# Moving the probability scaling, the reciprocal and the weight splits within the slots of an attention pipeline

## The edit

On ScalarE the scaling of step `s` moves from the end of slot `s` to slot `s + 1`, behind that slot's exponential and filler evictions and ahead of the rounding of the transposed probabilities. The weight split of a filled slot and the spreading of the keys move ahead of the GLA work of the slot. On VectorE the reciprocal of step `s` moves to slot `s + 1`, behind that slot's maximum, and the weight split moves from the end of the slot after a filled one into the filled slot itself, ahead of the GLA's gating and normalisation.

```diff
--- before.py
+++ after.py
@@ -807,6 +807,11 @@
                                              scale=GLA_DK ** -0.5).then_inc(gq_out, 1)
                     else:
                         nc.scalar.activation(arena[:, T_GK + n, :], bank[:, fill_bank(f), :], ACT.Copy).then_inc(gk_out, 1)
+                if 1 <= sl <= NS:
+                    s = sl - 1
+                    act.wait_ge(rinv_ready, s + 1)
+                    nc.scalar.activation(probs[steps[s][1]], probs[steps[s][1]], ACT.Copy,
+                                         scale=rinv[:, s:s + 1]).then_inc(probs_ready, 1)
                 if 2 <= sl < NS + 2:
                     s = sl - 2
                     act.wait_ge(pt_ready, s + 1)
@@ -828,6 +833,10 @@
                 if sl == 9:
                     act.wait_ge(a_dve, 5)
                     nc.scalar.activation(ga, gb, ACT.Exp, scale=-1.0 / TAU).then_inc(a_act, 1)
+                if sl in FILLED:
+                    split(v + 4, second=(second_in[0], 32) if v + 4 == U_GATE + 2 else None)
+                if sl - 1 in FILLED and FILLERS[FILLED[sl - 1]][0] == "k":
+                    spread_keys(FILLERS[FILLED[sl - 1]][1])
                 for g in gla_slots.get(sl, ()):
                     kind, n = gla_steps[g]
                     if kind == "kst":
@@ -853,14 +862,6 @@
                     if kind == "ms":
                         act.wait_ge(gms_ready, n + 1)
                         nc.scalar.activation(msq[:, n, :], gbank(g), ACT.Copy).then_inc(ms_out, 1)
-                if sl < NS:
-                    act.wait_ge(rinv_ready, sl + 1)
-                    nc.scalar.activation(probs[qb], probs[qb], ACT.Copy,
-                                         scale=rinv[:, sl:sl + 1]).then_inc(probs_ready, 1)
-                if sl in FILLED:
-                    split(v + 4, second=(second_in[0], 32) if v + 4 == U_GATE + 2 else None)
-                if sl - 1 in FILLED and FILLERS[FILLED[sl - 1]][0] == "k":
-                    spread_keys(FILLERS[FILLED[sl - 1]][1])
                 if sl == NS + 4:
                     act.wait_ge(ms_out, GLA_H)
                     nc.scalar.activation(msq, msq, ACT.Ln, scale=4.0, bias=eps_t[:, :]).then_inc(gla_act, 1)
@@ -1262,9 +1263,10 @@
                     dve.wait_ge(scores_ready, sl + 1)
                     V.tensor_reduce(neg_max[:, sl:sl + 1], bank[:, B_S[sl % 2], 0:kend], AX.X, ALU.max,
                                     negate=True).then_inc(max_ready, 1)
-                if sl < NS:
-                    dve.wait_ge(exp_done, sl + 1)
-                    V.reciprocal(rinv[:, sl:sl + 1], rowsum[:, sl:sl + 1]).then_inc(rinv_ready, 1)
+                if 1 <= sl <= NS:
+                    s = sl - 1
+                    dve.wait_ge(exp_done, s + 1)
+                    V.reciprocal(rinv[:, s:s + 1], rowsum[:, s:s + 1]).then_inc(rinv_ready, 1)
                 if sl in FILLED:
                     f = FILLED[sl]
                     kind, n = FILLERS[f]
@@ -1317,6 +1319,8 @@
                     dve.wait_ge(a_act, 6)
                     dve.wait_ge(a_dve, 6)
                     V.tensor_tensor(kin, kin, ga, ALU.mult).then_inc(a_dve, 1)
+                if sl in FILLED:
+                    split(U_FILL + FILLED[sl] + 4)
                 if sl in gated_slots:
                     n = gated_slots[sl]
                     dve.wait_ge(gr_ready, n + 1)
@@ -1330,8 +1334,6 @@
                         V.tensor_scalar(arena[:, T_OG[n], :], gbank(g), gn[:, n:n + 1], None, ALU.mult).then_inc(on_ready, 1)
                         dve.wait_ge(sq_hi_out, n + 1)
                         V.tensor_tensor(sq_lo, msq[:, n, :], sq_hi.bitcast(F32), ALU.subtract).then_inc(sq_lo_out, 1)
-                if sl - 1 in FILLED:
-                    split(U_FILL + FILLED[sl - 1] + 4)
             for n in range(GLA_H + 1):
                 if n < GLA_H:
                     tile = arena[:, T_OG[n], :]
```

## The program it belongs to

```python
def forgetting_attention(q, k, v, log_f):          # 8 heads of 64, blocks of 128 queries
    ...
        s = jnp.einsum('bqhd,bkhd->bhqk', qf[:, q0:kend], kf[:, :kend]) * scale
        s = jnp.where(mask, s + bias, -jnp.inf)
        p = jax.nn.softmax(s, axis=-1)
        outs.append(jnp.einsum('bhqk,bkhd->bqhd', p.astype(v.dtype), v[:, :kend]))

def hybrid_mixer(u, ...):
    z = u @ w_in
    ...
    y = jax.nn.sigmoid(gate_fox) * (o_fox @ w_branch_fox) + jax.nn.sigmoid(gate_gla) * (o_gla @ w_branch_gla)
    return y @ w_out
```

## The kernel as it stood

| | |
|---|---|
| time, median of 3 runs | 1108.43 us (1108.35 to 1109.27) |
| the profiled execution's own time | 1108.43 us |
| its span in the profile | 1106.7 us |
| TensorE matmul busy | 1091.3 us (99%) |
| VectorE busy | 578.8 us (52%) |
| ScalarE busy | 455.8 us (41%) |
| TensorE's share of the chain that ended last | 93% |

### Profiler output for the unedited kernel

One profiled execution on the slowest core, in us unless ns is written; L12 is line 12 of the kernel. 1 busy time (PEld: TensorE's weight loads), 2 busy tenths in 40 slices (PEclk: granted clock), 3 DMA queues, 4 the chain that ended last, 5 costly groups with the idle time before them and its releaser, 6 DMA issues.

```text
span 1106.7 us, 14939 instructions
## 1 busy us (share of the span) xinstructions
PE 1091.3 (99%) x5910; PEld 941.7 (85%) x5910; DVE 578.8 (52%) x703; ACT 455.8 (41%) x661; POOL 55.2 (5%) x83
## 2 busy tenths in 40 slices
PE   7999999999999999999999999999999999999997
PEld 5888888888888888888888888889899999998886
DVE  5544343443333755457665333447788778753334
ACT  6222222232223574657674222335454544542222
POOL 2000000000000200000000000014500000000001
PEclk9999999999999999999999999999999999999999
DMA  9533333323332255232124335315424324243311
GB/s 298 163 109 92 97 95 95 95 95 100 101 103 61 84 164 136 75 76 77 39 58 119 101 96 179 96 57 171 152 77 131 99 77 153 77 148 125 103 44 76
DMA packets 133331, 118.81 MB, mean 107 GB/s; under 512 B 6416, under 2 KB 119072, under 8 KB 133280
## 3 DMA queue, kind: packets, MB, share of 16 engines
q1 hardware_dynamic: 131104, 113.38, 33.5%
q10 hardware_dynamic: 1456, 2.10, 0.9%
q0 software_dynamic: 720, 2.62, 0.6%
HBM read 109.70 MB, written 6.29 MB: 105 GB/s over the span
## 4 chain that ended last, share of the span: by engine, by line
PE 93%; DVE 3%; ACT 2%; issue 1%; POOL 0%; DMA 0%; ACTq 0%; SPq 0%; DVEq 0%; POOLq 0%
PE bank L1403 24%; PE bank L1393 13%; PE bank L1394 13%; PE bank L1395 13%; PE bank L1523 5%; PE bank L1522 5%; PE bank L1521 5%; PE bank L1635 1%; PE bank L1636 1%; PE bank L1637 1%; PE bank L1458 1%; PE bank L1459 1%; PE bank L1460 1%; PE bank L1731 1%; PE bank L1741 1%
## 5 line engine op out<-in xcount | busy, mean ns | idle before, releaser
L916 DVE TENSOR_TENSOR w_lo<-raw,w_hi 128x1024 fp32r<-128x1024 f32 x130 | 166.0, 1278 | 208.2 <-ACT w_hi L503 208.1
L1393 PE MATMUL bank<-u_hi,w_hi 128*128 128x512 f32 x600 | 235.9, 393 | 0.2 <-issue 0.2
L1395 PE MATMUL bank<-u_hi,w_lo 128*128 128x512 f32 x600 | 233.8, 390 | 0.0
L1394 PE MATMUL bank<-u_lo,w_hi 128*128 128x512 f32 x600 | 233.6, 389 | 0.0
L503 ACT ACTIVATE w_hi<-raw 128x1024 fp32r<-128x1024 f32 x130 | 137.0, 1055 | 186.4 <-PE bank L1403 86.1
L1395 PEld LDWEIGHTS bank<-u_hi,w_lo 128*128 128x128 f32 x600 | 112.6, 188 | 23.8
L1393 PEld LDWEIGHTS bank<-u_hi,w_hi 128*128 128x128 f32 x600 | 112.7, 188 | 23.2 <-issue 0.5
L1394 PEld LDWEIGHTS bank<-u_lo,w_hi 128*128 128x128 f32 x600 | 112.8, 188 | 22.4 <-issue 0.2
L1403 PE MATMUL bank<-w_hi,a_hi 128*128 128x512 f32 x408 | 126.0, 390 | 0.0
L1403 PE MATMUL bank<-w_lo,a_hi 128*128 128x512 f32 x408 | 125.7, 389 | 0.0
L1403 PE MATMUL bank<-w_hi,a_lo 128*128 128x512 f32 x408 | 125.6, 389 | 0.0
(11 more groups left out here) (240 smaller groups left out, 1668.2 us busy)
## 6 DMA issues: line engine op xcount, KB each, us to landing
raw<-in_ffn_w_down SPq DMA_DIRECT2D x40, 512.0 KB, 3.4
raw<-in_w_in SPq DMA_DIRECT2D x40, 512.0 KB, 3.8
raw<-in_ffn_w_up SPq DMA_DIRECT2D x26, 512.0 KB, 3.9
raw<-in_ffn_w_gate SPq DMA_DIRECT2D x25, 512.0 KB, 3.8
raw<-in_ffn_w_gate SPq DMA_DIRECT2D x5, 1024.0 KB, 5.5
raw<-in_ffn_w_up SPq DMA_DIRECT2D x5, 1024.0 KB, 8.1
h_store<-h SPq DMA_DIRECT2D x2, 2048.0 KB, 9.4
h<-h_store SPq DMA_DIRECT2D x2, 2048.0 KB, 9.5
```

What stands on the lines that cost most here:

```text
L916: V.tensor_tensor(w_lo[:, slot(u), :], raw[:, slot(u), :], w_hi[:, slot(u), :].bitcast(F32), ALU.subtract).then_inc(lo_ready, 1)
L1393: mm(dst, w_hi[:, slot(u), w], rhs_hi[:, k - k0, :], start=k == k0, stop=False)
L1394: mm(dst, w_hi[:, slot(u), w], rhs_lo[:, k - k0, :], start=False, stop=False)
L1395: last = mm(dst, w_lo[:, slot(u), w], rhs_hi[:, k - k0, :], start=False, stop=k == k1)
```

## On the chip

Slower: a run takes 0.77% more time than it did.

The changed kernel takes 1116.48 us (median of 6 runs, 1115.69 to 1119.50) against 1108.46 us before: a ratio of 1.0077, with a 95% interval of 1.0065 to 1.0087, so 8.5 us on 1108.46. It is slower, and above the range of the prediction. The execution that was profiled took 1118.97 us; part of its distance to before arose ahead of the attention stage, as the next lines show.

The account below looks back on a forecast made before the run. The prediction took TensorE to bound the stage, with next to nothing to gain. Delays of 2 x 1.1 + 2 x 0.4 = 3.0 us on 1108.4 gave 1111.4 us, range 1108.4 to 1114.5.

Parts of the forecast that it names:

- That TensorE bounds the stage and has next to nothing to gain: Attention stage: TensorE has 99% of the span; in the attention slots its only waits above a third of a microsecond include one of 0.4 us.
- That the new order makes TensorE wait, for scaled probabilities above all: Slots 22 to 24: scaling ends at 540.97, where the transposes wanted it at 539.90, 1.07 us in all; slower 0.62.
- The place and the sum, 3.0 us from slots 18 to 32: Four groups of slots: 2 x 1.1 + 2 x 0.4 = 3.0 us lost on 1108.4.
- two of its four terms: Slots 18 to 20 and 26 to 28: only VectorE's split precedes the next maximum; estimated loss 0.4 us each.
- That both splits would cost TensorE 1.1 us in slots 22 to 24: Splits of 1.04 us (ScalarE) and 1.22 us (VectorE) move slot 23's maximum from 536.58 to near 538.84; transposes lose 1.07 us.
- The like place in slots 30 to 32: Slots 30 to 32: same shape as slots 22 to 24, both splits ahead of the maximum; 1.1 us lost.
- Slots 26 to 28, slots 18 to 20: Only VectorE's split stands ahead of the next maximum; estimated loss 0.4 us.
- The way to no loss, VectorE freed of its wait ahead of the reciprocal: Without 0.84 us stalls, two slots recover 1.7 of 2.26 us; TensorE stalls under half a microsecond: 1108.8 us; same 0.35.
- That waiting costs only its own length: Unstated: the sum 2 x 1.1 + 2 x 0.4 = 3.0 us counted delays alone, with no term for TensorE's clock.

## Review

### Why the prediction was wrong

The main cause: the scaling of the probabilities, which had stood at the end of its own slot, was put behind the exponential of the next step. With that move and the reciprocal's, but without the splits, the kernel took 1114.84 us, a ratio of 1.0047 to the kernel before; with the splits alone 1109.31 us, a ratio of 1.0000; and with both 1116.48 us, 1.0077. In step 14 the scaling ended 4.72 us before its transposes in the kernel before and, with the move, 0.05 us before them, which had been waiting for it.

- **That TensorE bounds the stage and has next to nothing to gain**: right. Before the change its longest wait there was 0.4 us, and the stage became 8.28 us longer.
- **That the new order makes TensorE wait, for scaled probabilities above all**: right in kind. The transposes wait for the scaling and fall 3.78 us behind by it in the changed kernel.
- **The place and the sum, 3.0 us from slots 18 to 32**: wrong, and this is the step that failed. Slots 14 to 17 were not summed, though slot 15 ends a filler and has splits too; slots 15 to 17 lost 3.43 us by waits (1.08 and 0.26 at the transposes of slots 15 and 16, 2.09 at the GLA matmuls of slot 17), and slots 17 and 18 lost 1.56 us more to the clock. The move alone made the scaling of step 14 end 5.75 us later after its scores (12.47 instead of 6.72 us), since between them stand the next step's maximum, VectorE's queue ahead of it, the exponential and a filler's eviction. The forecast did put the scaling behind the next exponential, but all of its sum was delay by the splits in front of the maximum, and two of its four terms, 0.4 us each, were given without a working. The price of the scaling's own move stood in it at nothing, and that was the larger part: 5.2 us by the ratio without the splits, the reciprocal's move included.
- **That both splits would cost TensorE 1.1 us in slots 22 to 24**: measured 0.0. The forecast let both delay the maximum of slot 23, 1.04 + 1.22 = 2.26 us. Without TensorE's delay up to there (7.38 us: 545.64 less 538.26) it started at 537.70, 1.12 us later than the 536.58 of before. ScalarE's split, from 541.49 to 542.56, added nothing: beside it VectorE was still waiting for scores of TensorE (1.96 us, up to 541.88) and then had a gate of 0.69 us to compute. The scaling made it with 0.20 us to spare. The like place in slots 30 to 32, forecast at 1.1 us, lost 0.69 + 1.36 = 2.05 us at its transposes; with the splits put back 0.67 + 0.37 = 1.04 us of it were still lost. Slots 26 to 28, forecast at 0.4 us, lost 0.39 us, but that agreement is luck: with the splits put back the same 0.39 us were lost there, so the split was not the cause. In slots 18 to 20, forecast at 0.4 us too, TensorE lost time only to the clock.
- **The way to no loss, VectorE freed of its wait ahead of the reciprocal**: the wait did go, from 25.9 to 0.2 us in the stage, but VectorE waited 25.4 us more for the rounding that ScalarE now made after the scaling. The wait had moved. It is no measure of the loss either: with the scaling cut to one column VectorE still waited 38.4 us there, and the kernel took 1109.4 us.
- **That waiting costs only its own length**: a term that was missing. TensorE waited 2.49 us for ScalarE's copy of the GLA's transposed keys, which was late because the maximum and the exponential of step 16 stood behind VectorE's split. About 1.3 us after it resumed its granted clock fell from 1.00 to 0.50, that is from 2.4 to 1.2 GHz, and stayed there from about 518.6 to 522.1 us; 1.56 us went with it. The Trainium skill, "TensorE: Matmul & The Clock Gate", section "Part 1: The HAM clock gate", has TensorE's clock at either 1.2 or 2.4 GHz, by how busy the engine has been of late; the 0.50 after a standstill agrees. With the scaling moved and the splits put back the longest wait was 0.9 us and the mean granted clock stayed at 1.00 through the stage. So the splits, which are free alone, cost some 3 us beside the moved scaling: mostly by this wait (slot 17 lost 2.09 us there instead of 0.48) and by the clock behind it.

Why none of the places tried was as good as the old one is seen from three kernels. Ahead of the rounding but in its own slot it was never late, yet the kernel took 1121.4 us: ScalarE's rounding, for which VectorE waits, then came behind the exponential, the reciprocal's way there and back and the scaling, and TensorE waited 3.0 and 1.9 us for copies of the GLA that ScalarE made late. One slot later and cut to one column it was nearly as displaced (11.46 us after the scores in step 14, against 12.47 in full and 6.72 before), and the kernel took 1109.4 us: the slack was gone, but TensorE did not wait for the scaling. One slot later and behind the rounding, with the splits at their old places, the exponential of step 16 kept its old distance to the scores (4.23 us, against 4.30 before), yet the kernel took 1114.2 us: the scaling of step 14 was late by its own position, at 12.37 us. At the end of its own slot it stood behind all that VectorE waits for in that slot and, in step 14, still 4.72 us ahead of its consumer. How the 5.2 us of the moved scaling divide between a longer round of hand-overs between ScalarE and VectorE and a later place of the scaling is not settled, since no kernel changed one of them alone: the scaling of one column, for instance, also ended 1.01 us earlier in step 14. The reciprocal's move was not tried without the scaling's either; in the trace with the splits put back ScalarE waited for the reciprocal once, 1.70 us in the last step, and TensorE 0.79 us behind it, so it has a part in the 5.2 us; that is the one place where the trace shows it.

### What to carry to other kernels

In a pipeline in which two engines pass work to and fro for a third that is always busy, the price of moving an operation one stage later is read from its slack, its end to the start of its consumer, in every slot and not only where the new neighbours stand: here a delay of 5.75 us met a slack of 4.72 us in step 14, and TensorE had to wait. In this kernel, work that no one waited for soon was best placed behind the last hand-over of its slot; ahead of it, it delayed the other engine, and one stage later it inherited the next stage's lateness. A wait that disappears from an engine off the critical path is no gain until it is seen that it hasn't turned up at the next semaphore.

### What the runs showed of the hardware

- A standstill of TensorE cost more than its length: after 2.49 us without a matmul the granted clock was 0.50 for about 3.4 us, and 1.56 us were lost beyond the wait. In the kernel with the scaling in its own slot ahead of the rounding, waits of 3.0 and 1.9 us were each followed by such a stretch, the second at 0.50 from 553 to 559 us. Waits of up to 0.9 us, with the scaling moved and the splits put back, were followed by none.
- ScalarE's scaling of 128x384 took 0.62 us and of a single column 0.29 us, so, as an estimate from these two, nearly half of it does not depend on the columns.
